# Rounding the running sums of stick-breaking attention on GpSimd instead of ScalarE

**Trace summary.** How to read it: one execution, slowest core, us unless ns; L and a number is a source line. 1 busy time by engine, 2 the same in 40 slices (tenths; PEclk the granted TensorE clock), 3 DMA queues, 4 the chain that set the end, 5 groups by cost and what they waited for, 6 DMA issues and landing times. The chain is left out here.

```text
span 2702.0 us, 36727 instructions
## 1 busy us (share of the span) xinstructions
PE 2615.7 (97%) x13899; PEld 2088.0 (77%) x13899; DVE 1233.4 (46%) x1714; ACT 679.6 (25%) x1336; POOL 1166.2 (43%) x930
## 2 busy tenths in 40 slices
PE   8999889999999999999999979899999999999998
PEld 6787457888888888887788867855888888888877
DVE  3233543323333333344644055566235555555568
ACT  3200761200000000014233145466131111111123
POOL 4342144244444444453455342414425555555553
PEclk9999999999999999999999989999999999999999
DMA  3111103111111111122111000002101111111112
GB/s 135 44 48 43 48 17 109 32 47 49 50 48 47 47 50 48 50 78 86 37 50 51 20 2 2 17 1 90 55 28 50 47 50 47 49 48 47 50 55 78
DMA packets 91024, 131.73 MB, mean 49 GB/s; under 512 B 9269, under 2 KB 57632, under 8 KB 90920
## 3 DMA queue, kind: packets, MB, share of 16 engines
q1 hardware_dynamic: 88288, 121.76, 15.0%
q10 hardware_dynamic: 2632, 8.51, 0.8%
HBM read 121.82 MB, written 8.42 MB: 48 GB/s over the span
## 5 line engine op out<-in xcount | busy, mean ns | idle before, releaser
L115 POOL TENSOR_TENSOR w_hi<-w_raw,zero 128x512 fp32r<-128x512 f32 x320 | 379.8, 1187 | 993.6 <-PE bank L1100 450.6
L1098 PE MATMUL bank<-xt_hi,w_hi 128*128 128x512 f32 x1232 | 479.6, 389 | 0.8 <-DVE x_sb L1331 0.8
L1099 PE MATMUL bank<-xt_lo,w_hi 128*128 128x512 f32 x1232 | 479.5, 389 | 0.0
L1100 PE MATMUL bank<-xt_hi,w_lo 128*128 128x512 f32 x1232 | 479.4, 389 | 0.0
L117 POOL TENSOR_TENSOR w_lo<-w_raw,w_hi 128x512 fp32r<-128x512 f32 x320 | 464.6, 1452 | 25.1
L1435 DVE TENSOR_TENSOR x_sb<-bank,x_sb 128x512 f32<-128x512 f32 x320 | 221.1, 691 | 203.6 <-PE bank L1134 203.2
L1098 PEld LDWEIGHTS bank<-xt_hi,w_hi 128*128 128x128 f32 x1232 | 231.3, 188 | 49.1 <-DVE x_sb L1331 1.2
L1100 PEld LDWEIGHTS bank<-xt_hi,w_lo 128*128 128x128 f32 x1232 | 231.3, 188 | 48.0
L1099 PEld LDWEIGHTS bank<-xt_lo,w_hi 128*128 128x128 f32 x1232 | 231.3, 188 | 47.9
L1393 DVE COPY hidden_raw<-bank 128x512 f32<-128x512 f32 x44 | 30.4, 692 | 326.0 <-PE bank L1100 326.0
L178 PE MATMUL bank<-xt_hi,w_hi 128*128 128x512 f32 x448 | 174.7, 390 | 0.0
(11 more groups left out here) (544 smaller groups left out, 4798.4 us busy)
## 6 DMA issues: line engine op xcount, KB each, us to landing
w_raw<-in_w_gate_up_dram SPq DMA_DIRECT2D x88, 256.0 KB, 3.1
w_raw<-in_w_ffn_up_dram SPq DMA_DIRECT2D x88, 256.0 KB, 3.1
w_raw<-in_w_mix_in_dram SPq DMA_DIRECT2D x56, 256.0 KB, 2.7
w_raw<-in_w_down_dram SPq DMA_DIRECT2D x44, 256.0 KB, 2.6
w_raw<-in_w_ffn_down_dram SPq DMA_DIRECT2D x44, 256.0 KB, 2.6
w_raw<-in_w_in_dram SPq DMA_DIRECT2D x40, 256.0 KB, 2.6
x_sb<-in_x_dram SPq DMA_DIRECT2D x4, 1024.0 KB, 8.3
gate_rows<-gate_sums SPq DMA_DIRECT2D x8, 512.0 KB, 6.3
```

What stands on the lines that cost most here:

```text
L115: pool.tensor_tensor(m.w_hi[:, u, :], m.w_raw[:, u, :], zeros, ALU.add).then_inc(m.hi_done, 1)
L1098: pe.matmul(m.psum[b][:, :], u_hi[:, col], m.xt_hi[:, k, tok], start=k == 0, stop=False)
L1099: pe.matmul(m.psum[b][:, :], u_hi[:, col], m.xt_lo[:, k, tok], start=False, stop=False)
L1100: mm = pe.matmul(m.psum[b][:, :], u_lo[:, col], m.xt_hi[:, k, tok], start=False, stop=k == KD - 1)
```

**Starting point.**

| | us |
|---|---|
| median of 3 runs | 2706.08 (2705.25 to 2706.75) |
| the profiled execution, its own time | 2704.12 |
| its span in the profile | 2702.0 |
| TensorE busy (matmuls) | 2615.7 (97%) |
| VectorE busy | 1233.4 (46%) |
| GpSimd busy | 1166.2 (43%) |
| ScalarE busy | 679.6 (25%) |

**Reference program.**

```python
def stick_breaking_attention(q, k, v):
    '''A[t,s] = sigmoid(z_ts) * prod_{s<j<t} (1 - sigmoid(z_tj)), z = q.k/sqrt(d), s < t strictly.'''
    ...
        z = jnp.einsum('bqhd,bkhd->bhqk', q[:, start:end], k[:, :end]).astype(jnp.float32) * scale
        log_beta = jax.nn.log_sigmoid(z)
        log_one_minus = jnp.where(strict, jax.nn.log_sigmoid(-z), 0.0)
        tail = lax.cumsum(log_one_minus, axis=3, reverse=True) - log_one_minus
        A = jnp.where(strict, jnp.exp(log_beta + tail), 0.0)
        outs.append(jnp.einsum('bhqk,bkhd->bqhd', A.astype(v.dtype), v[:, :end]))
```

**Change tried.** For the 16 units of the split steps, GpSimd makes `acc_hi` itself, by adding a column of zeros to the running sum with an output in fp32r, and then subtracts as before. ScalarE's copy to `acc_hi` and its semaphore are gone; the semaphore `later_split` now counts two passes per unit.

```diff
-    later_hi, later_split = m.sem("sb_later_hi"), m.sem("sb_later_split")
+    later_split = m.sem("sb_later_split")
...
             for p in range(SPLIT_FROM, L):
                 for u, h, bank, g, b in units(p):
+                    pool.wait_ge(later, u - LAG + 1)
                     if p >= SPLIT_FROM + 2:
                         pool.wait_ge(summed, u - LAG + 1)
-                    pool.wait_ge(later_hi, u - 2 * SPLIT_FROM + 1)
+                    pool.tensor_tensor(acc_hi[:, h, :], acc[:, h, :], m.zero[:, 0:1].to_broadcast([P, HALF]),
+                                       ALU.add).then_inc(later_split, 1)
+                    pool.wait_ge(later_split, 2 * (u - 2 * SPLIT_FROM) + 1)
                     pool.tensor_tensor(acc_lo[:, h, :], acc[:, h, :], acc_hi[:, h, :].bitcast(F32),
                                        ALU.subtract).then_inc(later_split, 1)
...
-                            pe.wait_ge(later_split, u - 2 * SPLIT_FROM + 1)
+                            pe.wait_ge(later_split, 2 * (u - 2 * SPLIT_FROM) + 2)
...
-                        dve.wait_ge(later_split, u - 2 * SPLIT_FROM + 1)
+                        dve.wait_ge(later_split, 2 * (u - 2 * SPLIT_FROM) + 2)
...
-            def later_high(p):
-                for u, h, bank, g, b in units(p):
-                    act.wait_ge(later, u - LAG + 1)
-                    if p >= SPLIT_FROM + 2:
-                        act.wait_ge(summed, u - LAG + 1)
-                    act.activation(acc_hi[:, h, :], acc[:, h, :], ACT.Copy).then_inc(later_hi, 1)
-
...
                 weights(p)
-                if SPLIT_FROM <= p + 2 < L:
-                    later_high(p + 2)
```

**Outcome.** The edit hardly moved the run time (+0.17%).

The kernel with the change takes 2708.56 us (median of 12 runs, 2707.11 to 2712.46); the kernel before, run beside it, takes 2704.77 us (2700.5 to 2708.41). The ratio is 1.0017 with a 95% interval of 1.0009 to 1.0024, which is 2.4 to 6.5 us slower (the two medians by themselves give 1.0014, 3.8 us). The profiled execution took 2708.07 us with a span of 2705.8 us; before it was 2704.12 us and 2702.0 us.

What follows compares the result with a forecast made beforehand. The prediction took TensorE's 4.91 us per split step as the bound, with GpSimd at 5.26 slightly slower despite its head start. The stage ending 0 to 3 us later, most likely one, gave 2707.0 us, range 2704.8 to 2710.5.

Steps and rivals of the forecast that it cites:

- The delay that was worked out: Split steps: GpSimd's 16 units end at 1865.5 against TensorE's need at 1864.56, some 0.9 us late, or 2.3.
- TensorE sets the pace: Middle of the split steps: TensorE is busy for all of 24.50 us, with a step every 4.91 us.
- No gain from a freer ScalarE: Split steps: taking 1.23 us of rounding per step off ScalarE gains nothing, as it is not the fullest engine.
- GpSimd's last split would come 0.9 us late: End of the split steps: 16 units at 2.63 us from 1823.39 end at 1865.5; TensorE wants the last at 1864.56.
- The price per unit: GpSimd in the split steps: rounding 1.187, subtract 1.362 and gap 0.08 us make 2.63 us per unit.
- the head start: GpSimd may begin splitting when the running sum is ready, at 1823.39; TensorE wants the last unit at 1864.56.
- VectorE as only a waiter for splits: Split steps: VectorE's additions wait for the same splits, but only the next step but one needs them; no cost counted.
- The stretch of passes: GpSimd beside VectorE: passes stretch to 3.3 us per unit, 11.6 us late, 2717 us; slower by over 0.2%: chance 0.08.

**Why the time was forecast rightly and the mechanism was not.**

(In what follows, a step is the work on two heads, 128 keys by 512 queries each; the stage is the stretch from TensorE's first `tri` product of the last step before the split to its first product of the next stage. SBUF is the memory of the tiles, PSUM that of TensorE's banks.)

**The main cause.** VectorE's additions to the running sums, with both operands in SBUF, do not run beside GpSimd's passes. Before, GpSimd had one pass per unit; the two additions of a step took 2.30 us and VectorE's step 4.69 us, under TensorE's 4.91. With the rounding on GpSimd as well it is at work without a gap, each addition meets a pass, the two take 3.08 us, and VectorE's step is 5.48 us. Beside an idle GpSimd such an addition took 0.69 us. VectorE sets the pace, TensorE waits 0.5 us per step for its softplus, and six of the steps are longer, by 3.92 us in all. With GpSimd's passes kept but on data that nobody reads or waits for, steps stayed at 5.48 us and the stage at 55.33 us (55.31 with the change, 51.39 before). With the additions replaced by a maximum that reads one operand from PSUM they took 0.68 us each, steps were 4.91 us, and the kernel took 2705.33 us, 1.0005 (0.9995 to 1.0014) of the time before.

The Trainium skill has a rule for this in "SBUF — State Buffer", section "SBUF: two separate sides": VectorE and GpSimd share one pair of ports, which a GpSimd operation that reads SBUF or a VectorE operation with two SBUF inputs holds to its end while the other waits. The trace agrees: 0.68 us for the form with a PSUM operand and 1.54 us in the mean for the sum of two SBUF tiles, beside the same passes.

**The time, right, and in part by luck.** 2707.0 us was forecast against 2706.08 before, so 0.9 us slower and within 0.2%. It came out 2708.56 us, inside the range of 2704.8 to 2710.5, and 3.8 us above the 2704.77 of the runs beside it (2.4 to 6.5 by the interval), four times the rise that was forecast. The stage was to end 0 to 3 us later and became 3.92 us longer. The delay that was worked out did not occur, another of the same order did, and the three runs of before lay 1.3 us above the median of all twelve; that brought the time so near.

**"TensorE sets the pace", right for before.** In the kernel before, with VectorE's additions shortened to 0.68 us by a PSUM operand, the time was 1.0001 (0.9992 to 1.0010) of that of before.

**No gain from a freer ScalarE, right.** With ScalarE's rounding left out and not taken over the kernel took 2705.43 us, 1.0004 (0.9995 to 1.0013).

**GpSimd's last split would come 0.9 us late, wrong; this is the step that failed.** The forecast let GpSimd do 16 units (one head each) at 2.63 us, 1.187 and 1.362 for the two passes and 0.08 between them, from the moment the first running sum is ready, and found the last one 0.9 us behind TensorE's need. The price per unit was near (5.49 / 2 = 2.74 us measured) and the head start held: a split finished at 1846.85 was used at 1850.03, and the last, done at 1865.65, at 1867.05. No split came late; TensorE waited for softplus. And the price was treated as GpSimd's own. Undisturbed, with the additions reading PSUM, the passes took 1.04 and 1.28 us and the four of a step 4.70 us from start to start (1840.28 to 1844.98), less than TensorE's 4.91; the rest is the time that VectorE's additions took from them. So a late split was computed out of a collision, and the other half of that collision, on VectorE, was put at nothing. It measured 0.78 us per step, of which VectorE's slack took up 0.22.

**VectorE as only a waiter for splits, wrong.** The forecast said that VectorE was as full as TensorE, and then priced nothing on it. Its 24.50 of 24.50 us hid both its slack, 0.22 us per step, and its weakness: additions of 1.2 us that need 0.69 when GpSimd is idle. The stretch of passes was named only as the way to a much slower kernel, at 3.3 us per unit on GpSimd, and there too the price was put on GpSimd (its 11.6 us on top of 2706.08 make 2717.7, not 2717). It was tied to work in the same running sums; with the passes moved to other tiles the loss was the same.

**Where the 3.9 us lie.** 1.04 us in the step from 16 to 17, the first two with a split, and 0.58 us in each of five more: 3.9 of the stage's 3.92. In the first, copies of VectorE that meet GpSimd's first passes (below) add to the additions. With the additions reading PSUM the copies were held up as long, and that step lost 0.31 us; with ScalarE's rounding left out alone, where GpSimd starts early as well, it lost 0.76.

**Neither engine is too slow by itself.** The steps of VectorE and of GpSimd have the same length after the change, since each addition waits for a pass and each pass for an addition. Left to themselves both fit into TensorE's 4.91 us: GpSimd's four passes take the 4.70 us above, and VectorE's caps, additions and softplus took 3.8 us (1845.96 to 1849.75) with ScalarE's rounding left out, where the additions met no pass.

**What stays open.** How the 1.04 us of the step from 16 to 17 divide between copies and additions was not separated. The run with unused passes has a median 3.2 us above that of the change, from other runs; its stage is equally long, and 3.0 us are spent earlier, where its own passes to make zeros hold up VectorE's copies.

**What to carry to other kernels.**

Before giving GpSimd work that runs beside VectorE, look at VectorE's operations with both operands in SBUF in the same stretch, and at its copies from SBUF to SBUF: if the former last longer than those with a PSUM operand of the same shape, as here before the change (1.23 us against 0.68), they may already be waiting for GpSimd, and more passes make more waits. Price the move on both engines, and against VectorE's slack to the engine that sets the pace (0.22 us per step here), not only against GpSimd's idle time. VectorE's caps and softplus, which read one operand from PSUM, took 0.68 to 0.69 us for 128x512 in the mean in every run here.

**What the runs showed of the hardware.**

The wait shows as busy time. The record of an operation that is held up is longer, and no idle time stands before it, so a VectorE that is busy for 21.95 of 21.95 us is partly waiting. The clearest case is a copy of 128x128 from SBUF to SBUF in the kernel after:

```profile
1821.69 0.22 DVE L2603 COPY later<-softplus 128x128 f32<-128x128 f32 x1
...
1821.83 0.55 DVE L2602 TENSOR_TENSOR later<-later,softplus 128x384 f32<-128x384 f32 x1
...
1821.99 1.29 POOL L2451 TENSOR_TENSOR later_hi<-later,zero 128x512 fp32r<-128x512 f32 x1 [51.80 <-DVE later L2603]
1822.29 1.06 DVE L2603 COPY later<-softplus 128x128 f32<-128x128 f32 x1
```

The same copy takes 0.22 us alone and 1.06 us beside GpSimd's pass, and the two end together, at 1823.28 and 1823.35. The pass in turn takes 1.29 us instead of 1.04; it begins while the addition of 1821.83 is at work.

GpSimd's back-to-back passes did not shut VectorE out, either: each of the two additions of a step got its turn after the pass that was running (1845.68 to 1848.76 for two, while GpSimd ran the rest of one pass, a whole one and part of a third).
